# Forgetting attention: cached keys and values for all samples at once on PE strips

### What is the reference?

```
k, v = split(n @ w_kv);  logf = log_sigmoid(n @ w_f + b_f)
k_all, v_all, logf_all = concat(past pages, own)      # a sample: 8 pages of 128 rows
F = cumsum(logf_all)
s = q.k * 64**-0.5 + F_q - F_k;  masked where key is later than query
o = softmax(s) @ v
```

### Which lines change?

The samples' attention is rewritten, and the windows' loop is unrolled:

- **Keys.** The key cache is handed over with features on rows (a page is 128 features x 8 tiles x 128 keys). The queries are scattered into zeroed stationary tiles `qz_of` of 128x32, one for each sample and feature tile, whose 32 columns are 8 samples x 4 heads. `key_pages(n)` takes two pages of one sample and does 8 matmuls on four strips, 256 moving columns each, adding into one PSUM bank for all samples; 32 such calls, four ahead of each of the eight key and value slots. The minus-F term is added by 8 matmuls with the identity, the own key by `own_scores`.
- **Softmax** of all samples at once, on (strip, sample, head) rows x 1024 keys: one maximum, two exponentials with sums. Then 8 transposes (`pastT`) and one of the own term.
- **Values.** `value_page(b, g)`: 4 matmuls on four strips, stationary 128x32, moving 256 columns of a page; 64 of them, plus `own_value` (K = 8) for each sample. `sample_turn` picks the right blocks with two matmuls of 8 columns.
- **The samples' own values** go through `samples_in` and `fold_sample_values`.
- **Queries** and the four `m1b` slots move ahead of keys and values, in turn (`fq` 0, `m1b` 0, `fq` 1, ...); h is modulated before n2.
- **Pages** are all issued by POOL, on 8 buffers used for keys and then for values; the first 8 key pages are loaded after retention, at the place of the four value pages. SP only streams weights, in one run.
- The staging copies, `query_everywhere`, and the per-sample chain of maxima and sums are gone. The two heads of a window stay as they were, with `Fsb` read directly as moving operand and a broadcast column as stationary one.

```diff
-S_KV = S_M1B + 4
-S_FQ = S_KV + 8
-S_FO = S_FQ + 4
+S_FQ = S_KVM + 8
+S_M1B = S_FQ + 1
+S_KV = S_FQ + 8
+S_FO = S_KV + 8
...
-            for j in range(4):
-                key_page(0, j, True)
-
-            stream(S_KVM, S_FO + 5)
-            for j in range(4, NPG):
-                key_page(0, j)
-            with sp.Fori(0, NS - 1) as it:
-                for j in range(NPG):
-                    key_page(it + 1, j)
-            stream(S_FO + 5, SLOTS)
+            stream(S_RET + 2, SLOTS)
...
+            with pool.Fori(0, NPAGES // PAGES - 1) as lap:
+                for r in range(PAGES):
+                    page_id = page_of(lap * PAGES + (PAGES + r))
+                    pool.wait_ge(page_used, lap * (PAGES // 2) + (r // 2 + 1))
+                    load_page(kcache, r, page_id)
+
+            for r in range(PAGES):
+                page_id = page_of(NPAGES + r)
+                pool.wait_ge(page_used, NPAGES // 2 - PAGES // 2 + r // 2 + 1)
+                load_page(vcache, r, page_id)
+            with pool.Fori(0, NPAGES // PAGES - 1) as lap:
+                for r in range(PAGES):
+                    page_id = page_of(lap * PAGES + (NPAGES + PAGES + r))
+                    pool.wait_ge(page_used, lap * PAGES + (NPAGES // 2 + r + 1))
+                    load_page(vcache, r, page_id)
...
+            def key_pages(n):
+
+                group, b = n // NS, n % NS
+                cols = slice(group % 2 * 256, group % 2 * 256 + 256)
+                if group % 2 == 0 and b == 0:
+                    scores_ps[0] = begin(("scores", group // 2))
+                ps, full = scores_ps[0]
+                r = 2 * n % PAGES
+                for e in range(2):
+                    pe.wait_ge(page_in[r + e], 16 * (2 * n // PAGES + 1))
+                keys = page[:, r:r + 2, :].rearrange("p e (t n) -> p t e n", t=KT)
+                for half in range(2):
+                    for s in range(MG):
+                        t = 2 * s + half
+                        mm(ps[strip(s), cols], qz_of[:, b, t, :], keys[:, t, :, :], b + half == 0, False,
+                           page_used if half and s == MG - 1 else None)
+                if b == NS - 1:
+                    for e in range(2):
+                        g = 2 * group + e
+                        mm(ps[:, g % 4 * P:g % 4 * P + P], past_F[:, g, :], ident, False, True,
+                           full if g % 4 == 3 else None)
+
+            scores_ps = [None]
...
+                pe.wait_ge(diag_ready, 1)
+                for m in range(2):
+                    moved(pe, ("fk", 3, m))
+                ps, full = begin("own")
+                for half in range(2):
+                    for s in range(MG):
+                        t = 2 * s + half
+                        mm(ps[strip(s), 0:NS], qa[:, t, :], fk[:, t, TP:T], half == 0, False)
+                mm(ps[:, 0:NS], past_tot[0:1, :], c_("minus", 1), False, False)
+                mm(ps[:, 0:NS], lf_diag, c_("minus", FH), False, True, full)
+
+            pe.wait_ge(n2s_ready, 1)
+            pe.wait_ge(queries_ready, 1)
+            for i in range(8):
+                for n in range(4 * i, 4 * i + 4):
+                    key_pages(n)
                 take_slot(S_KV + i)
-                for m in range(2):
...
+                if i < 4:
+                    for m in range(2):
+                        columns(("fk", i, m), S_KV + i, m, n2)
+                else:
+                    values("fv", S_KV + i, n2, i - 4)
+                    if i > 4:
+                        fold_sample_values(i - 5)
...
+            def value_page(b, g):
+                m = NPG * b + g
+                if g == 0:
+                    begin(("pv", b))
+                ps = bank[at["pv", b][0]]
+                pe.wait_ge(page_in[m % PAGES], 16 * ((NPAGES + m) // PAGES + 1))
+                for s in range(MG):
+                    mm(ps[strip(s), 0:256], pT_past[:, g, strip(s)], page[:, m % PAGES, 256 * s:256 * s + 256],
+                       g == 0, False, page_used if s == MG - 1 else None)
+
+            def own_value(b):
+                ps, full = bank[at["pv", b][0]], filled[at["pv", b][0]]
+                for s in range(MG):
+                    mm(ps[strip(s), 0:256], own_pT[:, strip(s)], v_sam[:, 256 * s:256 * s + 256], False, True,
+                       full if s == MG - 1 else None)
...
-            def query_everywhere(tag, b, it=None):
-
-                pe.wait_ge(one_ready, b + 1)
-                for i in range(2):
-                    ps, full = begin(("qb", i, tag), it)
-                    mm(ps[:], ones[0:NS, :], q_one[:, i * 512:(i + 1) * 512], True, True, full)
-
...
+            for b in range(NS):
+                value_page(b, 0)
+                value_page(b, 1)
+                head_turn(b, 0)
+                value_page(b, 2)
+                head_turn(b, 1)
+                value_page(b, 3)
+                head_values(b, 0)
+                value_page(b, 4)
+                head_values(b, 1)
+                value_page(b, 5)
+                if b + 1 < NS:
+                    head_scores(b + 1, 0)
+                value_page(b, 6)
+                if b + 1 < NS:
+                    head_scores(b + 1, 1)
+                value_page(b, 7)
+                own_value(b)
+                if b:
+                    sample_turn(b - 1)
+            sample_turn(NS - 1)
+
+            moved(pe, "oT")
...
+                nc.scalar.activation(p_past[:, i * 512:(i + 1) * 512], ps[:], ACT.Exp, bias=sneg,
+                                     accum_out=sum3[:, i:i + 1]).then_inc(free(("scores", i)), 1)
+            nc.scalar.activation(sum3[:, 2:3], most3[:, 2:3], ACT.Exp, bias=sneg).then_inc(past_exp, 1)
             moved(act, ("fv", 3, 0))
             moved(act, ("fv", 3, 1))
...
+            moved(dve, ("fq", 3, 0))
+            moved(dve, ("fq", 3, 1))
+            wait()
+            for r in range(2):
+                q_sam = fq[half[r], :, TP:T].rearrange("p (s m) b -> p m s b", m=2)
+                for m in range(2):
+                    at_row = 2 * m + r
+                    all_rows = qa[half[r], m::2, at_row::4]
+                    ins = nc.vector.tensor_copy(all_rows, q_sam[:, m])
+                    for s in range(MG):
+                        at_col = (2 * s + m) * MW + at_row
+                        by_sample = qz_cols[half[r]].rearrange("p (b n) -> p b n", b=NS)[:, :, at_col]
+                        ins = nc.vector.tensor_copy(by_sample, q_sam[:, m, s, :])
+            ins.then_inc(queries_ready, 1)
             add_bias("m1b", [(mod[1][:, 16:24, :], V_BMOD + 64)])

...
+            wait()
+            step(nc.vector.tensor_reduce(sneg, most3, AX, ALU.max))
+            wait()
+            tsc(sneg, sneg, -1.0, None, ALU.mult).then_inc(shift_ready, 1)
...
+            def sample_out(b):
+                ps = result(dve, ("pv", b))
+                tsc(o_sam[:, b, :], ps[:, 0:256], dinv, None, ALU.mult).then_inc(free(("pv", b)), 1)
...
-            def window(tag, b, it=None):
-                if tag != "first":
-
-                    dve.wait_ge(pd_ready, b)
-                    wait()
-                    step(nc.vector.tensor_copy(pO1, pO))
-                    wait()
-                    step(nc.vector.tensor_copy(dinv1, dinv))
...
+    s[S_FQ:S_FQ + 8] = np.stack([column_slots(w_fq), m1[8:12]], 1).reshape(8, P, SW)
...
-        "kcache": a["cache_k"].reshape(pool, PAGE, D),
+        "kcache": a["cache_k"].reshape(pool, PAGE, KT, P).transpose(0, 3, 2, 1).reshape(pool, P, D),
```

More of the change, by code:

```diff
@@ L112, in add @@
     def add(self, key, bank):
-        self.at[key] = (bank, self.count[bank], 0)
+        self.at[key] = (bank, self.count[bank])
         self.count[bank] += 1
[L116 to L123, removed]
 L = [0, 1, 2, 3]
@@ L273, in plan_turns, with head_scores @@
             t.add(("fq", i, m), L[(2 * i + m) % 4])
[L274 to L295, removed]
+        mods("m1b", i, i + 1)
+    t.add("flogit", X1)
+    for i in range(8):
+        if i % 4 == 0:
+            t.add(("scores", i // 4), (X0, M)[i // 4])
+        for m in range(2):
+            t.add(("fk", i, m) if i < 4 else ("fv", i - 4, m), L[(2 * i + m) % 4])
+        if i == 0:
+            t.add("logfT", X2)
+        if i == 1:
+            t.add("F", X1)
+        if i > 4:
+            t.add(("fvfold", i - 5), X2)
+        if i >= 4:
+            t.add(("fvs", i - 4), X1)
+        if i == 4:
+            t.add("own", X2)
+    t.add(("fvfold", 3), X2)
+    def head_scores(b):
+        for hh in range(2):
+            t.add(("ps", hh, b), L[hh])
+    head_scores(0)
+    for i in range(2):
+        t.add(("pastT", i), (X1, X2)[i])
+    t.add("ownT", X1)
+    t.add("oT", X2)
+    for b in range(NS):
+        t.add(("pv", b), (X0, M)[b % 2])
+        for hh in range(2):
+            t.add(("pT", hh, b), L[2 + hh])
+        for hh in range(2):
+            t.add(("po", hh, b), L[hh])
+        if b + 1 < NS:
```

(28 more changed lines are left out.)

683 lines of the change are left out of this document (243 added, 440 removed).

### What did one profiled run look like?

One profiled execution on the slowest core, in us unless ns is written; L12 is line 12 of the kernel. 1 busy time (PEld: TensorE's weight loads), 2 busy tenths in 40 slices (PEclk: granted clock), 3 DMA queues, 4 the chain that ended last, 5 costly groups with the idle time before them and its releaser, 6 DMA issues.

```text
span 1539.6 us, 19139 instructions
## 1 busy us (share of the span) xinstructions
PE 1382.9 (90%) x6334; PEld 754.0 (49%) x6346; DVE 644.8 (42%) x1699; ACT 247.8 (16%) x518; POOL 103.4 (7%) x198
## 2 busy tenths in 40 slices
PE   6999966999989999999899879988989889999995
PEld 4887543687854343344577523332325544343343
DVE  2232444310053535344300377778771253444444
ACT  2002223410022000000200111222120131000001
POOL 3330211100000000000000001111110000000000
PEclk8899998999989999999899856679679989999997
DMA  9864855757495999999943346677653639999991
GB/s 372 311 230 151 273 181 201 249 192 301 140 380 215 400 399 404 398 394 417 403 145 134 126 159 220 219 246 277 214 193 118 271 125 394 399 410 398 396 419 82
DMA packets 74347, 421.73 MB, mean 274 GB/s; under 512 B 9225, under 2 KB 10521, under 8 KB 35745
## 3 DMA queue, kind: packets, MB, share of 16 engines
q1 hardware_dynamic: 52704, 347.72, 57.9%
q0 software_dynamic: 20512, 67.65, 12.8%
q10 hardware_dynamic: 1056, 5.36, 0.9%
HBM read 398.55 MB, written 22.14 MB: 273 GB/s over the span
## 4 chain that ended last, share of the span: by engine, by line
PE 78%; DVE 10%; DMA 6%; issue 3%; ACT 2%; DVEq 1%; SPq 0%; POOLq 0%; ACTq 0%
PE bank L795 75%; DMA ring<-wstream 6%; PE bank L851 1%; DVE arena L2190 1%; DVE arena L2026 1%; DVE h L2186 1%; DVE x L2042 1%; DVEq L2021 1%; ACT arena L1543 1%; ACT xn L1426 1%; DVE arena L2055 1%; DVE arena L1740 1%; PE bank L809 0%; DMA x<-x_in 0%; PE bank L1342 0%
## 5 line engine op out<-in xcount | busy, mean ns | idle before, releaser
L795 PE MATMUL bank<-arena 128*128 128x264 f32 (+7 forms) x1200 | 409.6, 522 | 46.3 <-DVE x L2042 20.1
L795 PE MATMUL bank<-ring,arena 128*64 128x512 f32 (+3 forms) x1856 | 390.6, 558 | 13.6 <-issue 5.8
L795 PEld LDWEIGHTS bank<-arena 128*128 128x128 f32 (+3 forms) x1200 | 172.1, 170 | 261.1 <-issue 193.1
L795 PEld LDWEIGHTS bank<-ring,arena 128*64 128x64 f32 (+3 forms) x1856 | 141.0, 137 | 245.7 <-issue 206.7
L1408 ACT ACTIVATE arena<-bank 128x256 f32<-128x256 f32 (+6 forms) x186 | 87.1, 472 | 567.7 <-PE bank L795 468.0
L795 PE MATMUL bank<-h,ring 128*128 128x264 f32 x640 | 147.0, 391 | 0.0
L795 PEld LDWEIGHTS bank<-h,ring 128*128 128x128 f32 x640 | 122.9, 193 | 22.7 <-issue 1.3
L795 PE MATMUL bank<-arena,ring 128*128 128x264 f32 x512 | 117.6, 393 | 2.5 <-DMA ring<-wstream 1.7
L2042 DVE SCALAR_TENSOR_TENSOR x<-bank,mod,x 128x256 f32<-128x256 f32 x256 | 119.1, 472 | 0.0
L795 PEld LDWEIGHTS bank<-arena,ring 128*128 128x128 f32 x512 | 99.1, 194 | 20.4 <-issue 2.2
L795 PE MATMUL bank<-arena,cst 16*128 16x128 f32 (+9 forms) x242 | 83.3, 502 | 28.6 <-DVE arena L2251 19.7
(11 more groups left out here) (242 smaller groups left out, 905.9 us busy)
## 6 DMA issues: line engine op xcount, KB each, us to landing
ring<-wstream SPq DMA_DIRECT2D x296, 1024.0 KB, 8.7
arena<-vcache POOLq DMA_DIRECT2D x64, 512.0 KB, 5.5
arena<-kcache SPq DMA_DIRECT2D x64, 512.0 KB, 4.7
arena<-state POOLq DMA_DIRECT2D x28, 512.0 KB, 4.5
ss_out<-arena POOLq DMA_DIRECT2D x28, 512.0 KB, 3.9
xn<-state POOLq DMA_DIRECT2D x4, 512.0 KB, 4.9
ss_out<-xn POOLq DMA_DIRECT2D x4, 512.0 KB, 6.2
sp_out<-arena ACTq DMA_DIRECT2D x4, 512.0 KB, 2.7
```

The lines of the kernel that those rows point to most:

```text
L795: ins = nc.tensor.matmul(out, w, rhs, start=start, stop=stop, skip_group_check=True)
```

### How long did it take before?

| what | us |
|---|---|
| median of three runs | 1534.19 (1531.38 to 1535.48) |
| the profiled execution | 1541.3 |
| its span, first to last instruction | 1539.6 |
| granted TensorE clock, mean | 0.912 of full |
| PE busy | 1382.9 |
| DVE busy | 644.8 |
| ACT busy | 247.8 |
| DMA moved | 421.73 MB |

### What did the forecast say?

PE and its clock were taken as the bound, DVE's serial chain causing the drops. Terms 34.9 + 3.6 + 112 + 7 + 98 + 2 = 257.5 replace 429.1 us; with costs elsewhere −167, plus 1 for clock, from 1534.2: 1368 us, range 1340 to 1425.

### What happened to the run time?

Run time went down by 8.7%.

The kernel after takes 1399.5 us (median of 4 runs, 1391.95 to 1411.86), the one before 1534.1 (1531.38 to 1535.48) on the same chip: a ratio of 0.913 [0.907, 0.920]. Faster, 134.6 us, where 1368 us were forecast, inside the range of 1340 to 1425 and 31.5 us above its likeliest point.

What follows compares the result with a forecast made beforehand.

Steps and rivals of the forecast that it cites:

- The clock in the windows: Samples' eight attention windows: PE, without a serial chain, keeps full clock, so 12.2 us a window.
- rival 1: Windows at half clock after a feed hiccup or softmax's gap: all eight +68 us, 1436; half 1402; chance 0.17.
- The price of a window: One attention window: PE work 11.5 us plus 0.7 waiting, 12.2; eight windows 98, from 88 to 103.
- the wait for scaled probabilities: Windows' turns: PE waits on DVE's scaled probabilities, 0.8 us per turn before, 0.7 for both turns of a window after.
- The layout change of 0.1 us: Value pages: switching between full array and strips costs 0.1 us, some 13 times a window, 1.3 us, already summed.
- Keys and values: Key and value stage: PE alone 101 us, page feed 114, taking turns; 112 taken, ends 101 and 120.
- rival 2: Feed worse: bursts halve the clock, +3 us in 8 steps; POOL 1.6 us a page; together +30, 1398; chance 0.10.
- Queries, `m1b`, logits: Stage's start: query and `m1b` slots 34.9 us plus forget logits 3.6, at full clock, `m1b` stall gone.
- Softmax: Between last values and windows: fold, scores, transposes and a wait for DVE's maxima, 7 us, between 5 and 11.
- The ring's wait: Near 430 us: PE's slot wait grows from 8.14 to 13 us, as 8 pages load instead of 4, 5 us more.
- Rival 4: Key and value pages: strips do not run side by side, 177 us more, 1545 in all; chance 0.04.
- Rival 3: Feed and PE overlap better: keys and values 104, windows 11.3, softmax 5: −17 us, 1351; chance 0.08.

Runs made afterwards that it cites:

- both edits together: Kernel after the change, with the forget term on 128 rows and key groups two and two around half slots: 1365.0 us, ratio 0.889 to the kernel before.

### Why was the prediction right, and where it was not?

*The clock in the windows* is the step that failed: "PE has no serial chain left in the windows, and it held 1.00 through the same heads' work", so 12.2 us a window at full clock. The chain did go, and PE was idle for 0.15 of 116.5 us; but the clock fell all the same, with the two heads' 16-row matmuls, which the change leaves as they were. 8 windows and tail took 117.1 instead of 100. That is half of what rival 1 "in part" had (+34), with a cause that I did not name. Its price holds: 51.5 us at half clock cost 22.4, and 8.5 us on a window of 20.7 wholly at half is nearly the same share; its words "nearly doubles" say more than its sum. The rival's cause, a hiccup of the feed or the softmax's gap, is wrong: there is no wait in the stretch, and 128 rows alone remove every fall in softmax and windows. The Trainium skill ("TensorE: Matmul & The Clock Gate", section HAM oscillation — how this bites in real kernels) also names idle gaps as what brings the clock down; by that rule these windows would have stayed at full clock, and here the measurement decides against it. I had read the earlier trace rows as "idle brings it down"; the row at 940 to 945, which is at 0.50 without idle, could be read both ways. I took it as the aftermath of a stall.

*The price of a window*, 12.2 us, was right in its sum, in part by luck: with the clock at 1.00 the turns come every 12.2 us, but the wait for scaled probabilities, put at 0.7 us a window, is not there (0.9 us of idle in the whole stretch), so PE's own work was put 0.6 too low. A value page between two turns takes 0.57 rather than 0.5. Windows and tail take 94.7 us at full clock against 98 + 2: the last window has no scores, 4.2 us that the sum charged eight times and not seven. The layout change of 0.1 us and the 1.4 us of outputs are in that sum and cannot be told apart in it.

*Keys and values*, 112, were mis-sized by 7.7 us: the text had the two take turns ("neither is hidden in the other") but priced that at 11 us over PE's 101, and left it to rival 2 that the bursts also drop the clock. Measured were 15.6 us of waits for pages, as named, and 17.1 us at half clock, so 8.5 lost. Rival 2's first half came true in kind, then, for 8.5 us and not the 24 it had. Taking both off leaves 96, under the 101 that PE was given. Halving the burst gives 109. The feed was rightly put near the bound: 358 GB/s moved on average with POOL standing still for 8 us at a time, 380 with the smaller steps. The Trainium skill's HBM limit of about 358 GB/s for a core ("DMA: Bandwidth & Descriptors", section Specifications) would have given 122 us, close to what was measured, 119.7, and for another reason: the kernel with smaller steps, at 380 GB/s, shows that it was no bound.

*Queries, `m1b`, logits* came out as summed, 38.5 us, at full clock, and the `m1b` stall of the earlier trace rows went. *Softmax* took 8.5, within its 5 to 11, with the clock falling in its last 3 us. *The ring's wait* grew from 8.14 to 9.40 and not to 13; that stretch cost 3.7 rather than 5. Loading four of the pages later brings it to 7.9, as the reason given would have it.

*Rival 4*, that the strips don't run side by side, is refuted by the profile after, and its price is confirmed by the kernel that puts them on one. *Rival 3*, a better overlap, was not what happened, and is not reached by both edits together either: keys and values take 109.7 us and a window 12.2, not 104 and 11.3. That their 1365 us lie 3 below the forecast does not confirm it, for the forecast was made for the kernel without them. The total is in the range because this was drawn wide for the rivals; 31.5 us above is outside the ±25 that the forecast gave itself.

Not settled: why the clock in keys and values fell for between 17 and 31 us from kernel to kernel with nearly the same waits there (17.1, 23.9 and 30.7 in three profiles with the order of the kernel after), and why half clock from the output projection on varies from 20 to 38 us in the same way, with the same work and the same idle time. These two spreads are worth up to 7 and 9 us of a total, as much as some gains above.

### What carries over to other kernels?

Where a tensor engine is busy and its granted clock is 0.50, look at the contraction rows of what it does, not only for idle time before it: filling a short operand with zero rows left its matmuls as long as they were (0.49 for 0.48 us, 0.70 for 0.69) and gave back 16.5 us here. Where a ring of buffers is filled at a steady pace, take from it at that pace: two groups and half a slot instead of four and a whole one halved the waits. Price strips from a row that shows them in the same shapes; that held to 0.1 us a page.

### What was unexpected of the hardware?

The granted clock fell from the 2.4 to the 1.2 GHz level seven times in 116 us in which PE was busy without a pause; with 16-row matmuls widened to 128 rows, of which 112 are zero, it fell not once in the same work. Zeros in the added rows were enough. And in the kernel before, where PE also idles for 41 to 49 us of the stage, the same zero rows shortened the stretches at 1.2 GHz from 170 to 100 us in all, with as many falls: there the clock came back sooner.
